# Moving the retention scores' three products from the end of a head to behind the next block's transposed probabilities

## The diff under test

The three score products and their two waits leave the end of `head` and become the end of TensorE's `probabilities`, which runs behind block 0 of the next head, or behind the first block of the merge stage after the last head. On VectorE the copy of the transposed probabilities and then `decayed` come right behind the low part of block 1, ahead of that of block 2; before, `decayed` stood there and the copy behind block 2. In `normed` VectorE also waits for its own counted instructions to have ended.

```diff
         def normed(c, l, h):
 
             dve.wait_ge(pv_done, c.head)
+            c.settle()
             v.tensor_tensor(oa, X[1][:, 0:TOK].rearrange("p (t d) -> p t d", t=NT),
...
             low(c, 1)
             if prev is not None:
+                probabilities(c)
                 decayed(c)
             low(c, 2)
-            if prev is not None:
-                probabilities(c)
             low(c, 3)
...
                 if first and j == 0:
+                    probabilities(c)
                     decayed(c)
                     branch_low(c, l, 0, 4)
                 if first and j == 1:
-                    probabilities(c)
                     branch_low(c, l, 4, 7)
...
             for n in range(2):
                 ins = turned(X[3][:, n * P:(n + 1) * P], prob[:, B_Q1 + n * P:B_Q1 + (n + 1) * P])
             ins.then_inc(pt_done, 1)
+            pe.wait_ge(qr_ev, c.head)
+            pe.wait_ge(kr_ev, c.head)
+            mm(X[0][:, 0:256], krT[:, 0:P], qrT[:, 0:2 * P])
+            mm(X[0][:, 256:384], krT[:, P:2 * P], qrT[:, P:2 * P])
+            mm(X[0][:, 384:512], krT[:, PR:TOK], qrT[:, PR:TOK]).then_inc(rs_done, 1)
...
             gemm(7)
-
-            pe.wait_ge(qr_ev, H + 1)
-            pe.wait_ge(kr_ev, H + 1)
-            mm(X[0][:, 0:256], krT[:, 0:P], qrT[:, 0:2 * P])
-            mm(X[0][:, 256:384], krT[:, P:2 * P], qrT[:, P:2 * P])
-            mm(X[0][:, 384:512], krT[:, PR:TOK], qrT[:, PR:TOK]).then_inc(rs_done, 1)
```

## What the kernel has to compute

```python
# per layer, h = modulated rmsnorm(x)
u = h @ w_in                        # ret q, k, v, z | att q, k, v | merge gates
# retention, per head
qr, kr = rotary(q_r) * DK ** -0.5, rotary(k_r)
scores = einsum('bihd,bjhd->bhij', qr, kr) * dmask        # the "rotated scores"
o = einsum('bhij,bjhv->bihv', scores, v) + cross * (qr @ S)
S_new = S * gamma ** T + kdec.T @ v
# attention, per head
p = softmax(qa @ ka.T * DH ** -0.5 + bias)                 # the "probabilities"
ya = p @ va
# both branches meet
mixed = sigmoid(m_r) * (y_r @ w_br_ret) + sigmoid(m_a) * (y_a @ w_br_att)
x = x + g1 * (mixed @ w_out)
x = x + g2 * (relu(h2 @ w_up) ** 2 @ w_down)
```

## The kernel as it stood

| | |
|---|---|
| time, median of 3 (lowest, highest) | 1823.29 us (1823.04, 1823.86) |
| the profiled execution: time, span | 1822.13 us, 1820.5 us |
| TensorE matmul, busy | 1794.7 us, 99% of the span |
| TensorE weight load, busy | 1626.4 us, 89% |
| VectorE, ScalarE, GpSimd, busy | 915.0 us (50%), 764.4 us (42%), 358.8 us (20%) |
| share of TensorE in the chain that ended last | 96% |
| granted TensorE clock, mean | 0.999 |

### One profiled run, no edit

The page is one execution under the profiler, slowest core; times in us unless marked ns, Lnnn a source line. Parts: engine busy times, 40 slices in busy tenths (PEclk is TensorE's granted clock), DMA queues, the critical chain, the costliest instruction groups (busy, mean ns, idle before and its releaser), DMA issues.

```text
span 1820.5 us, 34747 instructions
## 1 busy us (share of the span) xinstructions
PE 1794.7 (99%) x11762; PEld 1626.4 (89%) x11762; DVE 915.0 (50%) x1390; ACT 764.4 (42%) x1427; POOL 358.8 (20%) x459
## 2 busy tenths in 40 slices
PE   7999999999999999999999999999999999999998
PEld 5788888889999999999988888888899999999998
DVE  3545555556433575543354555555564346655333
ACT  3444444446322355432234444444463234544222
POOL 2243433432000120000023333333300003000000
PEclk9999999999999999999999999999999999999999
DMA  9778888886666734356638788888865636343432
GB/s 354 197 193 219 224 222 222 224 226 197 221 203 202 278 100 128 121 168 217 211 110 213 206 211 223 233 227 224 232 199 191 209 118 207 106 132 120 133 126 101
DMA packets 500969, 347.98 MB, mean 191 GB/s; under 512 B 201787, under 2 KB 459773, under 8 KB 500870
## 3 DMA queue, kind: packets, MB, share of 16 engines
q1 hardware_dynamic: 480752, 292.13, 55.6%
q0 software_dynamic: 12592, 44.99, 7.6%
q10 hardware_dynamic: 7526, 9.58, 1.5%
HBM read 313.56 MB, written 34.37 MB: 191 GB/s over the span
## 4 chain that ended last, share of the span: by engine, by line
PE 96%; issue 2%; DVE 1%; ACT 1%; POOL 0%; DMA 0%; ACTq 0%; DVEq 0%; POOLq 0%
PE G L1511 50%; PE G L1535 31%; PE X L1643 8%; PE X L1471 2%; PE G L1758 2%; PE X L1558 2%; PE X L1535 1%; DMA crow<-in_c_sample_dram 0%; DVE wlo L1069 0%; PE X L1552 0%; ACT whi L757 0%; DVE rstd L1139 0%; POOL hs L605 0%; DVE hp L1155 0%; POOL hs L612 0%
## 5 line engine op out<-in xcount | busy, mean ns | idle before, releaser
L1069 DVE TENSOR_TENSOR wlo<-raw,whi 128x1024 fp32r<-128x1024 f32 x369 | 464.3, 1258 | 663.8 <-ACT whi L757 662.9
L757 ACT ACTIVATE whi<-raw 128x1024 fp32r<-128x1024 f32 x369 | 391.1, 1060 | 752.2 <-PE G L1511 441.5
L1535 PE MATMUL G<-whi,hhi 128*128 128x512 f32 x832 | 336.4, 404 | 4.9 <-DVE hlo L1163 4.1
L1535 PE MATMUL G<-wlo,hhi 128*128 128x512 f32 x832 | 325.9, 392 | 0.0
L1535 PE MATMUL G<-whi,hlo 128*128 128x512 f32 x832 | 325.5, 391 | 0.0
L1511 PE MATMUL G<-hhi,whi 128*128 128x384 f32 x704 | 237.1, 337 | 0.0
L1511 PE MATMUL G<-hhi,wlo 128*128 128x384 f32 x704 | 235.5, 335 | 0.0
L1511 PE MATMUL G<-hlo,whi 128*128 128x384 f32 x704 | 235.5, 334 | 0.0
L1535 PEld LDWEIGHTS G<-whi,hhi 128*128 128x128 f32 x832 | 156.6, 188 | 53.1 <-issue 17.0
L1511 PE MATMUL G<-ysp,whi 128*128 128x384 f32 x768 | 196.5, 337 | 0.0
L1535 PEld LDWEIGHTS G<-wlo,hhi 128*128 128x128 f32 x832 | 156.6, 188 | 34.4
(11 more groups left out here) (214 smaller groups left out, 2426.7 us busy)
## 6 DMA issues: line engine op xcount, KB each, us to landing
raw<-in_w_in_dram SPq DMA_DIRECT2D x256, 128.0 KB
raw<-in_w_in_dram SPq DMA_DIRECT2D x128, 256.0 KB
raw<-in_w_up_dram SPq DMA_DIRECT2D x64, 512.0 KB
raw<-in_w_down_dram SPq DMA_DIRECT2D x64, 512.0 KB
raw<-in_w_in_dram SPq DMA_DIRECT2D x49, 512.0 KB
kc<-in_cache_attn_k_dram SPq DMA_DIRECT2D x64, 256.0 KB, 7.3
vc<-in_cache_attn_v_dram SPq DMA_DIRECT2D x32, 512.0 KB, 7.9
st<-in_state_ret_dram POOLq DMA_DIRECT2D x32, 512.0 KB, 6.0
```

The lines of the kernel that those rows point to most:

```text
L757: return a.activation(out, in_, ACT.Copy)
L1069: v.tensor_tensor(wlo[:, j % SPLIT, :, :], raw[:, j % RAW, :, :], whi[:, j % SPLIT, :, :].bitcast(F32), ALU.subtract).then_inc(blk_split, 1)
L1535: ins = t.matmul(B[b][:, :], x[:, kp * WK + k, n * P:(n + 1) * P], w[:, k, :], start=first and k == 0 and x is hhi and w is w_hi, stop=las ...
```

## Expected

TensorE, busy 99% of the span, was taken to bound the kernel; 1.3 us less and up to 2.9 us more at seams were expected nearly to cancel, leaving about 0.3 us gain: 1823.0 us, between 1820.0 and 1825.6.

## Timing with the edit

The edit hardly moved the run time (+0.45%).

The change makes the kernel slower: 1830.62 us (1830.25 to 1831.96) against 1823.16 us (1821.73 to 1823.86), six runs each, a ratio of 1.0045 with a 95% interval from 1.0033 to 1.0057 (estimated from all runs; the two medians alone give 1.0041).

A forecast was written before the change was run, and what follows sets the result against it.

The forecast's parts named there:

- its own worst case: Seam of transposes and small float32 products costs its full 0.18 us, old seam gives nothing back: 1823.3 + 2.9 = 1826.2 us.
- New waits are unlikely: Behind block 0, moved scores end near 335.5 and decayed scores near 336.5, before output products start at 338.69.
- Only the seams between small and large matmuls can change: On TensorE, same instructions run; old seam's loss saves 1.3 us, new one behind the transposes costs up to 2.9 us.
- At the merge stage: ScalarE waits for the scores a block longer, twice in the run; no cost in us was given.

## Afterwards

### Why the prediction was wrong

The prediction was 1823.0 us, no change; measured were 1830.62 us, outside its range (1820.0 to 1825.6) and beyond the 1826.2 us of its own worst case.

- **The main cause** is a new wait of TensorE, 0.47 us long, for a PSUM bank at the start of each next head. The score products at the end of a head had also been a spacer. Behind them block 0, the first weight block of the next head, starts, and its second token tile (of three) is accumulated in a PSUM bank that ScalarE still reads for the retention gates. Before the change the bank came free 0.47 us ahead of need. With the products (0.79 us) gone from in front of block 0, and with them the seam (the 0.08 us more that the first large matmul behind a small group costs), the tile is wanted 0.79 + 0.08 = 0.87 us earlier: 0.40 us before the gates end, 0.45 with the 0.05 that the release takes. The trace shows 0.47 (wanted at 333.05 us, started at 333.52). The twelve matmuls from there to the end of block 0 take 2.90 us instead of 12 x 0.227 = 2.72, another 0.18 us, most of it in the first two steps (0.35 and 0.24 us). With the 0.01 us by which the seams changed in all, a head takes 45.68 us instead of 45.02, and it happens 14 times: 14 x 0.66 = 9.2 us, where the span grew by 9.1. With the banks freed earlier, by running the gates ahead of the last exponential, and the products still moved, the kernel took 1822.25 us, a ratio to the kernel before of 1.0001 (0.9991 to 1.0010).
- **The step that failed: "New waits are unlikely."** It asked when the moved products' results, and the delayed weights, are needed, and was right on both: the decayed scores are there 3.2 us early (338.84 against 342.07), and VectorE's new order alone (the copy and the decayed scores ahead of the low part of block 2), put into the kernel before, changed nothing (ratio 1.0001, 0.9991 to 1.0010). It didn't ask what starts earlier: the work that had stood behind the products. The slack was in the trace of the kernel before, in the end of the gates at 330.75 us against the start of the second tile at 331.22. A slack shows as no wait at all, so a list of waits can't warn of it.
- **"Only the seams between small and large matmuls can change."** By this the prediction took 0.08 us per head off for the seam that goes and put up to 0.18 on for the new one behind the transposes, and expected the two nearly to cancel. That part of the sum held in its total. The seam in front of block 0 went (0.08 us less per head), and the transposes, now followed by the products, take 0.66 us instead of 0.57, 0.09 more. The two cancel: with the bank's wait gone, a head takes 45.02 us with the products at either place.
- **At the merge stage**, where ScalarE was said to wait a block longer for the scores, no loss was forecast, and that held: the pass from the last head of a layer to it takes 45.26 us in both kernels.
- **How far the bank's wait follows the work in front of block 0.** With the first of the three products back at the end of the head, half of their columns, the kernel took 1824.68 us (ratio 1.0014, 1.0005 to 1.0024) and a head 45.20 us. The bank then comes free at 331.21 us and the tile starts at 331.27: the slack is just used up. Putting only half of the work back takes away most of the loss, which fits a slack of fixed size, and not a price per seam, of which this kernel has one more. What is left, 0.18 us per head or 2.5 us in 14 passes, agrees with the 2.4 us by which its median lies above that of the kernel before (1822.27 us in the same runs).

What holds the bank is a serial chain on ScalarE: the last exponential (0.61 us), a table load (1.28 us), the gates (0.66 us for two). In front of it stands a copy that waits for products of the head's last block, and the gates end 2.95 us behind that copy's start in both kernels (330.75 - 327.80 and 333.47 - 330.52), so the release stayed where it was while block 0 came earlier. The Trainium skill, "ScalarE: Activation LUTs", section "What ACT_TABLE_LOAD costs", gives about 1283 ns for the load; the trace agrees, at 1.28 us in both kernels. The same section of the Trainium skill adds a drain of about 1380 ns to each switch of tables; the trace shows none here, for the first gate starts 1.29 us after the load does (331.52, 332.81). The page "Perfetto Trace Analysis" of the Trainium skill says under "Matmuls" that independent matmul groups should rotate through PSUM banks so that the evacuation of one overlaps the matmuls of the next. This kernel does so: block 0 takes its free bank first, which hides 1.36 us of the chain (six matmuls at 0.227 us). In the kernel before, the rotation hid the evacuation with 0.47 us to spare, and only as long as the score products stood in between.

### What to carry to other kernels

Before work is moved off the engine that sets the time, find what starts earlier in its place, and for each buffer that this overwrites compare the end of its last reader with the new start; a slack smaller than the moved work becomes a wait, though the waits of the trace show nothing there. Small work between large blocks can pay twice, as work and as the time in which another engine frees a bank. If such work has to move, let the other engine free the bank earlier first: here that made the same move free of loss, but worth nothing either (1822.25 us with the gates ahead of the last exponential and the products moved, 1822.62 us with the gates ahead alone).

### What the runs showed of the hardware

- Here a wait cost more than its length: where the second tile started 0.47 us late, the next two matmuls fell another 0.14 us behind their usual pace (steps of 0.35 and 0.24 us instead of 0.227); with only the first score product put back the tile started 0.03 us late, and the next matmul followed after 0.33 us. The wait holds back the weight load as well: elsewhere in block 0 a weight load is entered one matmul ahead (332.60 for the matmul at 332.82), here together with its matmul (333.52). That this is what the slow step comes from is likely but not shown.

```profile
332.60 0.19 PEld L1535 LDWEIGHTS G<-wlo,hhi 128*128 128x128 f32 x1
333.52 0.19 PEld L1535 LDWEIGHTS G<-whi,hhi 128*128 128x128 f32 x1 [0.74 <-ACT zs L900]
```

- The table load of ScalarE took 1.28 us, and the first Silu started 1.29 us after the load had (331.52, 332.81): no further time for the switch shows.
